# Moving the stores of gated activations and their sums from SyncE's queue to GpSimd

**Profiler page.** How to read it: one execution, slowest core, us unless ns; L and a number is a source line. 1 busy time by engine, 2 the same in 40 slices (tenths; PEclk the granted TensorE clock), 3 DMA queues, 4 the chain that set the end, 5 groups by cost and what they waited for, 6 DMA issues and landing times.

```text
span 2765.6 us, 43088 instructions
## 1 busy us (share of the span) xinstructions
PE 2627.0 (95%) x15215; PEld 2325.1 (84%) x15215; DVE 1593.7 (58%) x3141; ACT 1186.9 (43%) x2227; POOL 486.9 (18%) x628
## 2 busy tenths in 40 slices
PE   4999999999976999999799999999999999999998
PEld 1888888999954777777699998889999888999986
DVE  3533333422346666666688887876444677655577
ACT  1333334432332345445454445653333465434465
POOL 0100000000014555445011211002121100211101
PEclk7999999999978999999899999999999999999999
DMA  9443426221257655554597787977777787888787
GB/s 326 145 142 111 142 88 195 68 96 69 74 205 223 210 188 192 168 194 154 163 307 257 255 270 270 295 253 246 238 233 253 265 293 254 271 286 276 255 282 250
DMA packets 431178, 585.03 MB, mean 212 GB/s; under 512 B 42660, under 2 KB 306870, under 8 KB 430818
## 3 DMA queue, kind: packets, MB, share of 16 engines
q1 hardware_dynamic: 424724, 575.99, 62.4%
q10 hardware_dynamic: 6288, 6.88, 0.8%
HBM read 415.39 MB, written 169.59 MB: 212 GB/s over the span
## 4 chain that ended last, share of the span: by engine, by line
PE 43%; DVE 3%; DMA 3%; ACT 1%; SPq 1%; issue 1%; POOL 0%; DVEq 0%; ACTq 0%
PE acc_ps L3647 12%; PE acc_ps L3607 10%; PE acc_ps L3608 10%; PE acc_ps L3609 10%; DMA f_w_lo<-scratch_sums 1%; DMA f_sum<-scratch_h2t 0%; DVE f_w_lo L4096 0%; DVE f_w_lo L4102 0%; DVE f_h_lo L4096 0%; DMA scratch_sums<-f_w_lo 0%; DMA f_raw_u<-in_f_w_down 0%; ACT f_h_hi L3803 0%; DMA f_raw_g<-scratch_wd_sums 0%; DMA f_raw_u<-scratch_wd_sums 0%; DVE f_cg L4076 0%
## 5 line engine op out<-in xcount | busy, mean ns | idle before, releaser
L3607 PE MATMUL acc_ps<-f_h_hi,f_w_hi 128*128 128x384 f32 (+1 forms) x1816 | 598.2, 329 | 13.1 <-PEq L4361 6.2
L3609 PE MATMUL acc_ps<-f_h_hi,f_w_lo 128*128 128x384 f32 (+1 forms) x1816 | 594.8, 328 | 0.0
L3608 PE MATMUL acc_ps<-f_h_lo,f_w_hi 128*128 128x384 f32 (+1 forms) x1816 | 593.9, 327 | 0.0
L3607 PEld LDWEIGHTS acc_ps<-f_h_hi,f_w_hi 128*128 128x128 f32 x1816 | 342.1, 188 | 16.4 <-issue 11.2
L3608 PEld LDWEIGHTS acc_ps<-f_h_lo,f_w_hi 128*128 128x128 f32 x1816 | 341.6, 188 | 0.1
L3609 PEld LDWEIGHTS acc_ps<-f_h_hi,f_w_lo 128*128 128x128 f32 x1816 | 341.4, 188 | 0.0
L967 PE MATMUL p_unit<-w_in_hi,p_ht_hi 128*128 128x512 f32 (+1 forms) x544 | 205.9, 378 | 10.0 <-DVE p_ht_lo L706 7.7
L967 PE MATMUL p_unit<-w_in_hi,p_ht_lo 128*128 128x512 f32 (+1 forms) x544 | 201.3, 370 | 0.0
L967 PE MATMUL p_unit<-w_in_lo,p_ht_hi 128*128 128x512 f32 (+1 forms) x544 | 201.1, 370 | 0.0
L1080 PE MATMUL p_unit<-p_ht_hi,w_in_hi 128*128 128x384 f32 (+1 forms) x576 | 190.3, 330 | 2.4 <-ACT p_m L514 1.2
L1081 PE MATMUL p_unit<-p_ht_lo,w_in_hi 128*128 128x384 f32 (+1 forms) x576 | 189.2, 329 | 0.0
(11 more groups left out here) (633 smaller groups left out, 5672.2 us busy)
## 6 DMA issues: line engine op xcount, KB each, us to landing
f_w_hi<-scratch_sums SPq DMA_DIRECT2D x84, 512.0 KB, 4.0
f_w_lo<-scratch_sums SPq DMA_DIRECT2D x84, 512.0 KB, 5.5
f_raw_g<-in_f_w_gate SPq DMA_DIRECT2D x64, 512.0 KB, 4.0
f_raw_g<-scratch_wd_sums SPq DMA_DIRECT2D x105, 256.0 KB, 3.9
f_raw_g<-in_f_w_down SPq DMA_DIRECT2D x90, 256.0 KB, 4.3
scratch_sums<-f_w_hi SPq DMA_DIRECT2D x44, 512.0 KB, 2.8
scratch_sums<-f_w_lo SPq DMA_DIRECT2D x44, 512.0 KB, 3.7
scratch_mid_ops<-f_mids SPq DMA_DIRECT2D x44, 384.0 KB, 3.0
```

Source lines behind the costliest of these rows:

```text
L3607: t.matmul(dst, hi, h_hi[:, op, k, 0:w], start=(opening and k == 0), stop=False, skip_group_check=True)
L3608: t.matmul(dst, hi, h_lo[:, op, k, 0:w], start=False, stop=False, skip_group_check=True)
L3609: last = t.matmul(dst, lo, h_hi[:, op, k, 0:w], start=False, stop=(k == 3), skip_group_check=True)
```

**Old kernel.**

| | before |
|---|---|
| device time, median of 3 | 2763.57 us (2763.28 to 2770.22) |
| profiled execution, its own time | 2767.37 us |
| profiled execution, span | 2765.6 us |
| TensorE matmul busy | 2627.0 us (95%) |
| VectorE busy | 1593.7 us (58%) |
| ScalarE busy | 1186.9 us (43%) |
| GpSimd busy | 486.9 us (18%) |
| granted TensorE clock, mean | 0.975 |
| stores of `mid`, 384 KB, 44 of them, issue to landing | 3.0 us |
| stores of the sums, 576 KB, 22 of them, issue to landing | 4.5 us |

**Reference program.**

```python
D_MODEL, D_FF, CONV_F = 1024, 2816, 3
h2 = _rmsnorm(x, g_ffn) * (1 + sc2) + sh2
g = h2 @ f_w_gate                 # 1024 x 2816
u = h2 @ f_w_up                   # 1024 x 2816
gconv, new_fconv = _causal_dwconv(g, f_conv, f_conv_w, f_conv_b)
x = x + gt2 * ((jax.nn.silu(gconv) * u) @ f_w_down)   # 2816 x 1024
```

**Change tried.** The three stores leave SyncE's program and are issued by GpSimd, directly behind the four operations of the same pair, after a wait for the fourth. In SyncE's program the waits for the gated activations and their sums go with them. The order of the three stores, their places in memory and the semaphores that they raise stay. In the first pass the stores no longer stand ahead of `store_sums`; in the later ones they no longer stand between the loads of groups 2 and 3 of the weight sums. The store of a pass's last pair no longer stands at step 2 of the down products.

```diff
-            def store_mid(s, q):
-
-                w, h = spans[s][2], pairs[s] * P
-                dst = S["mid_ops"][s, q] if isinstance(q, int) else (
-                    S["mid_ops"][s, bass.ds(q, 1)].rearrange("o p n -> (o p) n"))
-                sp.wait_ge(s_mid, q * 2 + (s * KF + 2))
-                sp.wait_ge(s_msum, q * 4 + (s * QF * 4 + 4))
-                sp.dma_start(dst[:, w:2 * w], mid[1][:, 0:w]).then_inc(s_mst[1], 16)
-                sp.dma_start(dst[:, 0:w], mid[0][:, 0:w]).then_inc(s_mst[0], 16)
-                sp.dma_start(dst[:, 2 * w:2 * w + 3 * h], right[:].rearrange("p a n -> p (a n)")[:, 0:3 * h]
-                             ).then_inc(s_mst_sums, 16)
-
...
-                begins = j == 0 and not (static and f == 0)
-                if begins and s == 0:
-                    store_mid(s, q - 1)
                 if not (static and f == KF - 1):
                     if s == 0:
                         store_sums(f + 1)
                     else:
                         load_sums(s, f + 1, 2, P5)
-                        if begins:
-                            store_mid(s, q - 1)
                         load_sums(s, f + 1, 3, P3)
...
-                    if n == 2:
-                        store_mid(s, QF - 1)
...
                 g.tensor_tensor(s4, a12, s2, ALU.subtract).then_inc(s_msum, 1)
+                w, dst = spans[s][2], S["mid_ops"][s, q]
+                pool.wait_ge(s_msum, 4 * n + 4)
+                pool.dma_start(dst[:, w:2 * w], mid[1][:, 0:w]).then_inc(s_mst[1], 16)
+                pool.dma_start(dst[:, 0:w], mid[0][:, 0:w]).then_inc(s_mst[0], 16)
+                pool.dma_start(dst[:, 2 * w:2 * w + 3 * h], flat[:, 0:3 * h]).then_inc(s_mst_sums, 16)
```

**Forecast.** TensorE was taken to bound the feed-forward part, busy 1372.75 of 1396 us. Loads going earlier gave 1 us less, buffer waits 0 to 2 us more: in effect no change, 2763 us, range 2757 to 2774 us.

**Effect.** The kernel needs nearly the same time, 0.14% more.

The changed kernel takes 2772.7 us (median of 20 runs, 2769.55 to 2779.76). The kernel before takes 2770.6 us over its 20 runs (2763.28 to 2773.72), 7 us more than the three runs that were known at first. The ratio is 1.0014, with a 95% interval of 1.0008 to 1.0021: slower by 0.14%, or some 4 us, small and clear of zero. The medians differ by 2.1 us only; it is the means that differ by 3.9 us. Single executions of the changed kernel lie up to 10 us apart. The profiled execution has a span of 2769.3 us against 2765.6.

A forecast was written before the change was run, and what follows sets the result against it.

The forecast's parts named there:

- In effect no change, 2763 us: Whole kernel: 1 us less for the loads, 0 to 2 us more for the buffers, so 2763 us.
- the range: Whole kernel: the forecast time was put between 2757 and 2774 us.
- within 0.3%: Whole kernel: time changed by no more than 0.3% either way, chance 0.75.
- three issues per pair: On GpSimd, mostly idle: the change adds three store issues per pair of column blocks.
- the sum: Whole kernel: 1 us less for earlier loads plus 0 to 2 us more for buffer waits, giving 2763 us.
- Loads of the weight sums that go earlier give back 1 us: SyncE's queue: loads freed from the stores' waits save TensorE 1 us, at most 3.5 us.
- The buffers come free in time, mostly: Gated activation buffers: free 12.5 to 14 us after gating, rewritten after 15.2; VectorE waits perhaps 5 us, little reaching TensorE.
- The two issues: On GpSimd, before the first gated activation buffer comes free: two store issues add at most 2 us.
- The rival: GpSimd's stores land some 4 us later, about 15 us of VectorE's waits reach TensorE: 2779 us; slower by over 0.3%, 0.20.

**Why the prediction was wrong.**

The cause of the loss first. GpSimd's drain at the end of the program takes 9.20 us in the changed kernel against 1.10 us before, and the other engines, the last of them (SyncE) ready at 2764.9 us, wait for it until 2769.1: 4.2 us. With nothing added but an earlier drain of GpSimd, some 140 us before the end, where it is idle, the last one takes 1.09 us and the kernel is at 0.9996 (0.9985 to 1.0006) of the time before, against 1.0014 (1.0008 to 1.0021) without it. Up to 99 transfers the length goes with the number that GpSimd has issued since its last drain: 1.10 us with none, 1.19 with one, 3.81 with 33 (the stores of the sums moved alone, ratio 0.9994), 9.20 with 99, the kernel's own or 99 small ones of 2 KB. With 198 it was 8.47 us, which this count alone doesn't give; how far the rule holds beyond 99 is open.

Point by point:

- **"In effect no change, 2763 us."** The ratio is 1.0014 and its interval leaves 1 out, so it was a small change to the slower side, for a reason that the prediction didn't have. The measured 2772.7 us lies inside the range, but most of its distance from 2763 isn't the change's: the kernel before, at 2763.57 us in the three runs known then, has a median of 2770.6 us over twenty. The chance for "within 0.3%", 0.75, went to what happened.
- **The step that failed: what the change adds on GpSimd was taken to be three issues per pair, on an engine mostly idle.** That left out the end of the program. There an engine's drain is waited for by all, however idle the engine was. The profile of before showed how much room there was: GpSimd's drain was over at 2761.5 us, 4 us ahead of SyncE at 2765.4. What a transfer would add to the drain stood in no row of it; the runs gave 0.082 us. So of 99 x 0.082 = 8.1 us of lengthening some 4 us were free and the rest was not: about 4 us, the term missing from the sum.
- **Loads of the weight sums that go earlier give back 1 us.** TensorE's wait for them did fall from 1.1 to 0.4 us, in one execution each. But the loads did not move. Around the stores that SyncE issued at 2011.86 us in the kernel before, the loads of groups 2 and 3 of the weight sums start at 2010.59 and 2014.78 us, and after the change at 2011.75 and 2015.83. The whole program stands 1.05 us later there (a load of the gate weights shortly before starts at 1989.90 and 1990.95), so the first load is 0.1 us later and the second at the same place. They wait for TensorE's progress: SyncE's wait for it grew from 208.5 to 247.2 us, which takes up 38.7 of the 68.5 us (37.5 and 31.0, at two lines) in which it had waited for the sums.
- **The buffers come free in time, mostly.** The mechanism is there, and was sized too small: VectorE waited 11.2 us for landed stores and not 5. The two issues took 1.1 us and not up to 2, but the store that frees the first buffer, the second of the three, took up to 8.6 us to land, where 6.7 was the most in the sum. None of the wait is seen at the end: TensorE is busy 1372.52 us in the 1396 us of the part, against 1372.75, and the last store is issued 0.47 us earlier.
- **The rival: stores by GpSimd land 4 us later, 2779 us.** It didn't happen. By size the medians moved by -0.3 to +2.1 us: 384 KB from 3.0 to 4.5 us, 576 KB from 4.5 to 6.6, 320 KB from 5.7 to 5.4. The Trainium skill's page "DMA: Bandwidth & Descriptors", section "Specifications", puts the first byte at about 1 us for GpSimd's transfers and 0.6 for SyncE's. These landings, which count the longer issue too and move both ways, neither confirm nor deny a difference of 0.4 us.

**What to carry to other kernels.**

Where GpSimd issues transfers, look at the drain of every engine at the end of the program, at who comes last there, and by how much; here, up to 99, each transfer made GpSimd's drain 0.082 us longer. If that would end last, put a drain of GpSimd where it idles, behind its last transfer, or keep the number low: 33 of the 99 cost nothing here. And taking transfers out of a queue helps only the ones behind them that wait for the queue; SyncE's loads waited for TensorE.

**What was not expected of the hardware.**

- GpSimd's drain grew by 0.082 us for each of up to 99 transfers issued by it (all of 128 rows), 2 KB or 576 KB, even where all had landed some 130 us before. It was 9.202 us for 99 of the kernel's stores and 9.201 for 99 small ones.
- With 198 transfers GpSimd stopped once by itself, for 2.07 us ahead of the 114th, in both runs that had so many, and the last drain was 8.47 us where nothing drained it earlier. What the stop does stays open.
- 99 stores of 2 KB, 0.2 MB in all, slowed the kernel before by 0.9% when its own stores stayed with SyncE, and TensorE's waits for loads rose to 14.2 us. With its own stores on GpSimd too, the same small ones made the ratio 1.0017, and 1.0004 with an early drain. What makes that difference stays open.
